# Rotary rotation: nine fp32 permutation products replaced by SBUF-to-SBUF transfers that exchange halves

**Trace summary.** The page is one execution under the profiler, slowest core; times in us unless marked ns, Lnnn a source line. Parts: engine busy times, 40 slices in busy tenths (PEclk is TensorE's granted clock), DMA queues, the critical chain, the costliest instruction groups (busy, mean ns, idle before and its releaser), DMA issues. The chain is left out here.

```text
span 1088.6 us, 16266 instructions
## 1 busy us (share of the span) xinstructions
PE 1061.6 (98%) x5655; PEld 875.3 (80%) x5655; DVE 611.2 (56%) x1365; ACT 473.7 (44%) x1057; POOL 483.3 (44%) x276
## 2 busy tenths in 40 slices
PE   7999999999999999999999999999999999999997
PEld 6888888888878888888888888877788887766775
DVE  6777747667646635512122125446966767644677
ACT  6654346566543431531331333343334444454544
POOL 5786313232436775774575575355222122113230
PEclk9999999999999999999999999999999999999999
DMA  7554431211106154354442543514112011000011
GB/s 219 141 136 131 108 97 49 78 56 52 53 28 207 53 174 155 98 173 136 117 154 93 157 154 98 150 36 100 40 39 68 21 39 50 19 21 10 21 69 78
DMA packets 167157, 100.08 MB, mean 92 GB/s; under 512 B 30424, under 2 KB 160812, under 8 KB 166060
## 3 DMA queue, kind: packets, MB, share of 16 engines
q1 hardware_dynamic: 166924, 99.06, 31.2%
q10 hardware_dynamic: 160, 0.07, 0.0%
HBM read 95.69 MB, written 3.16 MB: 91 GB/s over the span
## 5 line engine op out<-in xcount | busy, mean ns | idle before, releaser
L1259 POOL TENSOR_TENSOR wlo<-stage,whi 128x1024 fp32r<-128x1024 f32 (+1 forms) x105 | 274.1, 2615 | 215.7 <-ACT whi L762 215.3
L2269 PE MATMUL ps<-hhi,whi 128*128 128x512 f32 (+1 forms) x728 | 306.9, 422 | 1.9 <-DVE gated L2030 0.9
L2269 PE MATMUL ps<-hhi,wlo 128*128 128x512 f32 (+1 forms) x728 | 296.6, 407 | 0.0
L2269 PE MATMUL ps<-hlo,whi 128*128 128x512 f32 (+1 forms) x728 | 288.6, 400 | 0.0
L2269 PEld LDWEIGHTS ps<-hhi,whi 128*128 128x128 f32 (+1 forms) x728 | 137.0, 188 | 36.3 <-issue 5.4
L1357 POOL TENSOR_TENSOR wlo<-stage,whi 128x1024 fp32r<-128x1024 f32 (+3 forms) x40 | 73.4, 1837 | 206.0 <-ACT whi L1049 206.0
L762 ACT ACTIVATE whi<-stage 128x1024 fp32r<-128x1024 f32 x104 | 109.7, 1056 | 120.8 <-PE ps L2269 88.7
L2269 PEld LDWEIGHTS ps<-hhi,wlo 128*128 128x128 f32 (+1 forms) x728 | 137.2, 189 | 30.0 <-issue 6.6
L2269 PEld LDWEIGHTS ps<-hlo,whi 128*128 128x128 f32 (+1 forms) x728 | 137.1, 188 | 26.2 <-issue 1.9
L2269 PE MATMUL ps<-ahi,whi 128*128 128x512 f32 x312 | 124.2, 398 | 3.4 <-POOL alo L1309 3.4
L1137 ACT ACTIVATE prob<-ps,aneg 128x128 f32<-128x128 f32 (+1 forms) x96 | 50.7, 528 | 168.9 <-DVE aneg L2061 129.5
(11 more groups left out here) (395 smaller groups left out, 1756.1 us busy)
## 6 DMA issues: line engine op xcount, KB each, us to landing
stage<-dn_w_in SPq DMA_DIRECT2D x32, 512.0 KB, 4.1
stage<-mlp_w_up SPq DMA_DIRECT2D x32, 512.0 KB, 4.6
stage<-mlp_w_down SPq DMA_DIRECT2D x32, 512.0 KB, 4.6
mod_w<-ada_w SPq DMA_DIRECT2D x8, 1536.0 KB, 6.7
stage<-w_in SPq DMA_DIRECT2D x17, 512.0 KB, 3.6
gcrow<-gc_rows SPq DMA_DIRECT2D x16, 256.0 KB, 3.8
stage<-dn_w_out SPq DMA_DIRECT2D x8, 512.0 KB, 3.4
stage<-w_in SPq DMA_DIRECT2D x9, 256.0 KB, 3.1
```

Source lines behind the costliest of these rows:

```text
L1259: pool.tensor_tensor(wlo[:, slot, 0:ks, 0:cols], stage[:, slot, 0:ks, 0:cols], whi[:, slot, 0:ks, 0:cols], ALU.subtract).then_inc(s["w_lo" ...
L2269: mm = pe.matmul(bank, w[:, slot, k - ks[0], 0:width], x[:, k], start=(i == 0), stop=(i == len(todo) - 1))
```

**Timings so far.**

| | us |
|---|---|
| median of three runs | 1091.7 (1089.49 to 1092.17) |
| span of the profiled execution | 1088.6 |
| TensorE (PE) busy | 1061.6 (98%) |
| VectorE (DVE) busy | 611.2 (56%) |
| GpSimd (POOL) busy | 483.3 (44%) |
| ScalarE (ACT) busy | 473.7 (44%) |

**Task.**

```python
# rotary rotation, of every query and key head (64 wide in NSA, 32 wide in MLA)
# first, second = the two halves of the head; angle = position * 10000 ** (-d / half)
# out = [first * cos - second * sin, second * cos + first * sin]
...
qg = rope(q.reshape(B, S, NSA_HEADS, dk), positions)
kb = rope(k_slc.reshape(B, S, G, dk), positions)
kband = band(rope(k_win.reshape(B, S, G, dk), positions))
kc = rope(kc, positions[:, cmp_end])
...
q_rot = rope(q[..., MLA_NOPE_DIM:], positions)
k_rot = rope(k_rope[:, :, None, :], positions)[:, :, 0]
```

**Patch.** The exchange of halves is made by transfers from SBUF to SBUF that ScalarE issues behind its eviction: four of 32 rows for a tile with heads of 64, two of 16 rows for kr, eight of 16 rows for an MLA query tile. They write into one of two buffers (`rsin`, and `rs1`, which is left over from an earlier stage). The sign goes into the frequency from which the sine table is made. VectorE then multiplies that buffer by the sine in place. The fill matmuls keep their number and order. One small product, of the compressed keys, stays and takes a matrix without signs.

```diff
+SWAPS = ROPE + ["up 0", "up 1"]
+SWAP_DMAS = {name: 2 if name == "kr" else 8 if name[0] == "u" else 4 for name in SWAPS}
+SWAP_BUF = {name: n % 2 if n < len(ROPE) else 0 for n, name in enumerate(SWAPS)}
...
+    parts["halves"] = np.eye(P)[i ^ 32]
...
-        f = np.array([inv[(p - first) % width % half] if first <= p < (P if first == 0 else 96) else 0.0 for p in range(P)])
+        f = np.array([inv[p % half] * (-1.0 if p % width < half else 1.0) for p in range(P)])
...
+            def exchange(name, src, free):
+                half = 32 if name in AUXU else MR // 2
+                first, last = (MN, MD) if name == "kr" else (0, P)
+                if free:
+                    after(act, "dve", free)
+                for r in range(first, last, half):
+                    other = first + (r - first ^ half)
+                    act.dma_start(swapped(name)[r:r + half, :], src[other:other + half, :]).then_inc(swap_in[SWAP_BUF[name]], 16)
+            def exchanged(name):
+                act.wait_ge(swap_in[SWAP_BUF[name]], swap_count(name))
...
-                            after(act, "pe", f"rot {last}")
+                            exchanged(last)
...
                 done(act.activation(dst, src, ACT.Copy), f"ev {name}")
+                rope = "kr" if name == "gk" else name
+                if rope in ROPE:
+                    r = ROPE.index(rope)
+                    after(act, "act", f"ev {name}")
+                    exchange(rope, dst, f"post {ROPE[r - 2]}" if r >= 2 else None)
...
                     done(act.activation(qraw[g][:, :], aux_bank(f"q rope {g}"), ACT.Copy), f"ev q rope {g}")
+                    after(act, "act", f"ev q rope {g}")
+                    exchange(f"up {g}", qraw[g], ("post q3", "q ready 3")[g])
...
-                after(dve, "pe", f"rot {name}")
+                dve.wait_ge(swap_in[SWAP_BUF[name]], swap_count(name))
...
-                done(dve.tensor_tensor(rsin[rows_, :], aux_bank(f"rot {name}")[rows_], table[rows_, 2 if name == "kr" else 0], ALU.mult),
+                part = swapped(name)
+                done(dve.tensor_tensor(part[rows_, :], part[rows_, :], table[rows_, 2 if name == "kr" else 0], ALU.mult),
...
-            def rotate(name):
-                x = AUXU.index(name) if name != "kr" else AUXU.index("gk")
-                job = f"rot {name}"
-                job_free(pe, job)
-                after(pe, "act", f"ev {'gk' if name == 'kr' else name}")
-                bank = aux_bank(job)
-                if name == "kr":
-                    mm = pe.matmul(bank[0:MD], K2["rot_m"][MN:MD, 0:MD], raw[MN:MD, x % 3], start=True, stop=True)
-                else:
-                    mm = pe.matmul(bank, K2["rot"], raw[:, x % 3], start=True, stop=True)
-                done(mm, job)
...
-            def project_rot(g):
-                job = f"rot up {g}"
-                job_free(pe, job)
-                after(pe, "act", f"ev q rope {g}")
-                done(pe.matmul(aux_bank(job), K2["rot_m"], qraw[g][:, :], start=True, stop=True), job)
...
-                if i in (5, 17, 21):
-                    rotate(f"q{(5, 17, 21).index(i) + 1}")
...
-                if i - 1 in ROPE_STEP:
-                    project_rot(ROPE_STEP.index(i - 1))
```

More of the change, by code:

```diff
@@ L85 @@
 ROPE = ["ks", "q0", "kr", "kw", "q1", "q2", "q3"]
[L87 to L92, removed]
+SWAPS = ROPE + ["up 0", "up 1"]
+SWAP_DMAS = {name: 2 if name == "kr" else 8 if name[0] == "u" else 4 for name in SWAPS}
+SWAP_BUF = {name: n % 2 if n < len(ROPE) else 0 for n, name in enumerate(SWAPS)}
+JOBS = {"turn vs": ("dve", "post vs"), "turn gate": ("dve", "post gate"), "turn vw": ("dve", "post vw"), "root 1 across": ("act", "ev root 1"), "hidden k": ("dve", "hidden k"),
+        "hidden v": ("dve", "hidden v"), "second layer": ("dve", "block values"),
+        "rotate kc": ("dve", "kc sin"), "block scores 0": ("dve", "scaled 0"),
         "block scores 1": ("dve", "scaled 1"), "latent sums": ("dve", "latent base"), "block turned 0": ("act", "ev block 0"),
@@ L96 @@
         "block values 2": ("dve", "block out 2"), "block values 3": ("dve", "block out 3")}
-JOBS.update({"q rope 0": ("act", "ev q rope 0"), "rot up 0": ("dve", "sin up 0"),
+JOBS.update({"q rope 0": ("act", "ev q rope 0"),
              "q up 0": ("act", "ev q up 0"), "k up 0": ("act", "ev k up 0")})
@@ L148, in shape_constants_2 @@
     parts["cmp_one"] = (seen * 1.0).reshape(P, -1)
[L149 to L158, removed]
+    parts["halves"] = np.eye(P)[i ^ 32]
+    for name, width in (("freq", 64), ("freq_m", 32)):
         half = width // 2
         inv = np.float32(10000.0) ** (-np.arange(half, dtype=np.float32) / np.float32(half))
-        f = np.array([inv[(p - first) % width % half] if first <= p < (P if first == 0 else 96) else 0.0 for p in range(P)])
+        f = np.array([inv[p % half] * (-1.0 if p % width < half else 1.0) for p in range(P)])
         parts[name] = f[:, None]
@@ L279, in build @@
         const2 = sb("const2", [P, max(b for _, b in const2_cols.values())])
-        place[0] += -place[0] % 128
+        place[0] = scratch + 25 * 128
         K2 = {n: const2[:, a:b] for n, (a, b) in const2_cols.items()}
@@ L380, in build @@
         w1_in = [sem(f"w1_in{b}") for b in range(2)]
+        swap_in = [sem(f"swap_in{b}") for b in range(2)]
         tiles = range(KT)
@@ L385, in build @@
             "pe": ["mlp sums", "mlp across", "modulation", "positions turned", "square sums 2", "root 2 across",
-                "rot ks", "turn vs", "rot q0", "turn gate", "rot kr", "rot kw", "turn vw", "square sums 1",
-                "root 1 across", "rot q1", "hidden k", "hidden v", "rot q2", "second layer", "rotate kc", "rot q3",
+                "turn vs", "turn gate", "turn vw", "square sums 1",
+                "root 1 across", "hidden k", "hidden v", "second layer", "rotate kc",
                 "block scores 0", "block scores 1", "latent sums", "block turned 0", "block turned 1",
                 "latent root 0", "latent root 1", "block values 0", "block values 1", "block values 2",
[1 row of a table removed]
[1 row of a table added]
                 "latent values 2", "latent values 3", "q up 1", "k up 1", "turned 0", "turned 1", "turned 2",
[1 row of a table removed]
[1 row of a table added]
                 "turned 6", "oC0", "oC1", "oC2", "oC3", "oC4", "oC5", "turned 7 0", "oC6", "oC7", "oD0 0", "oD1 0",
@@ L519, in value_bank, with swapped, swap_count @@
             return 7 if i < N_STEPS - 2 else 2 + i % 2
+        def swapped(name):
+            return (rsin, rs1)[SWAP_BUF[name]]
+        def swap_count(name):
+            return 16 * sum(SWAP_DMAS[m] for m in SWAPS[:SWAPS.index(name) + 1] if SWAP_BUF[m] == SWAP_BUF[name])
         def rope_rows(h):
@@ L1183, in jobs @@
                         after(act, "pool", "cos up 0")
+                        exchanged("up 0")
                     done(act.activation(v_mla[:, c, :], aux_bank(f"latent values {c}"), ACT.Copy), f"latent values {c}")
@@ L1904, in rotated @@
                     for g in range(2):
-                        ins = dve.tensor_tensor(dst[group(g), g], rcos[group(g), :], rsin[group(g), :], ALU.add)
+                        ins = dve.tensor_tensor(dst[group(g), g], rcos[group(g), :], part[group(g), :], ALU.add)
                     done(ins, f"post {name}")
                 else:
-                    done(dve.tensor_tensor(dst[rows_], rcos[rows_, :], rsin[rows_, :], ALU.add), f"post {name}")
+                    done(dve.tensor_tensor(dst[rows_], rcos[rows_, :], part[rows_, :], ALU.add), f"post {name}")
             def turned_rows(b, name):
@@ L2144, in jobs @@
                     g = ROPE_STEP.index(i - 2)
-                    after(dve, "pe", f"rot up {g}")
-                    done(dve.tensor_tensor(rsin[:, :], aux_bank(f"rot up {g}"), table[:, 2], ALU.mult), f"sin up {g}")
+                    dve.wait_ge(swap_in[SWAP_BUF[f"up {g}"]], swap_count(f"up {g}"))
+                    part = swapped(f"up {g}")
+                    done(dve.tensor_tensor(part[:, :], part[:, :], table[:, 2], ALU.mult), f"sin up {g}")
                 if i in (57, 58, 59, 65, 77, 78, 79, 82):
@@ L2152, in jobs @@
                     r = group(1 - h % 2)
-                    done(dve.tensor_tensor(qm[r, h % 4], rcos[r, :], rsin[r, :], ALU.add), f"q ready {h}")
+                    done(dve.tensor_tensor(qm[r, h % 4], rcos[r, :], swapped(f"up {h // 4}")[r, :], ALU.add), f"q ready {h}")
                 if i in (69, 70):
@@ L2784, in rotate_kc @@
                 after(pe, "dve", "kc")
-                done(pe.matmul(aux_bank("rotate kc")[:, 0:2 * NCP], K2["rot"], ktmp[:, 0].rearrange("p g n -> p (g n)"),
+                done(pe.matmul(aux_bank("rotate kc")[:, 0:2 * NCP], K2["halves"], ktmp[:, 0].rearrange("p g n -> p (g n)"),
                                start=True, stop=True), "rotate kc")
@@ L2903, in _ @@
             some2(6)
-            rotate("ks")
             some2(4)
             turn("vs")
```

(12 more changed lines are left out.)

**Estimate beforehand.** TensorE was taken to bound the kernel around the rotations: 7.7 us of products plus a vanished 1.6 us wait gave 9.3 us, less some 2.3 us, so 7 us less: 1084.7 us, range 1081.5 to 1091.5.

**Outcome.**

| | before | after |
|---|---|---|
| median, us | 1091.01 (1089.4 to 1092.17, 5 runs) | 1110.56 (1109.32 to 1114.19, 5 runs) |
| span of the profiled execution, us | 1088.6 | 1107.5 |
| TensorE busy, us | 1061.6 | 1062.3 |
| TensorE not busy, us (span less busy) | 27.0 | 45.2 |

What follows compares the result with a forecast made beforehand.

Steps and rivals of the forecast that it cites:

- the eviction ahead of the first transposes: At ks and q0, ScalarE's issues delay the eviction that the transposes of vs wait for; most of 1 to 2 us.
- the new waits of TensorE: Over the whole kernel, 1 to 2 us of added TensorE waiting, mostly behind the first evictions (ks, q0).
- the sum: Whole kernel: 9.3 us to be had less some 2.3 us, so 7 us less.
- the price of an issue: On ScalarE, as long as SyncE's 0.37 us: 1.5 us for four, 3.0 us for eight, during which no exponential starts.
- the slack behind it: TensorE, two steps behind the exponentials, takes up most of VectorE's possible 1 to 2 us wait at q1 to q3.
- nine products of 0.85 us: Rotation products removed from TensorE: 7.7 us, with the vanished 1.6 us wait at "up 1" at most 9.3 us.
- Their landing time, 2.0 us: A 64 KB transfer between SBUF tiles lands in 2.0 us; exchange about 3.5 us after eviction, 5.0 us for MLA queries.
- the halves of "up 0": Eviction ends at 927.55, exchange at about 932.6, before VectorE comes to its sine at 933.14: no wait.
- The far end of the forecast: Issues and late landings delay the softmax chain 1.5 us at nine places, 13.5 against 7.7 saved: 1097 us; chance slower 0.09.

**Why the prediction was wrong.**

The forecast was 1084.7 us, 7 us less; measured were 1110.6 us, 19.5 us more. The mechanism that cost the time, issues that hold ScalarE ahead of the softmax chain, stood in the prediction, and so did one of the places, the eviction ahead of the first transposes. The step that failed is its size: the new waits of TensorE were put at 1 to 2 us (the sum took off 2.3), and TensorE stood 18.2 us longer than before, 45.2 us not busy against 27.0. Two things made that term too small, the price of an issue and the slack behind it. The clock, which fell at the new waits, was no term of the sum; and the gain set against them, nine products of 0.85 us or 7.7 us, was not to be had in full either.

**The main cause.** ScalarE issues the 42 transfers itself, in its own order of work, and stands for about 0.6 us at each: 2.5 us at a tile of four, 5.0 us at a tile of eight, 24.9 us in all. Exponentials, evictions and splits that are ready wait behind them, and TensorE waits for those: 4.0 us at each of the two MLA query tiles ("up 0" and "up 1"), 3.2 us at the first tiles and 2.3 us at the third attention step behind them, 1.5 to 1.8 us at the query tiles q1 and q3. Two runs show it from both sides. With the same transfers issued by SyncE the kernel took 1091.3 us, beside 1090.2 us of the kernel before. With all nine products kept and only the issues added to ScalarE, moving under 1 KB each and waited for by nobody, it took 1110.9 us. So neither the bytes, nor the landing, nor VectorE's wait for it made the 19.5 us.

**The price of an issue was taken from the wrong row.** The prediction used the 0.37 us of a weight load that SyncE issues. The issues of the change take 0.61 us in the median. The trace of the kernel before held a closer neighbour, four copies from one SBUF tile to another that SyncE issues before the MLA steps (count: least, median, largest ns):

```profile
L746 SPq DMA_DIRECT2D km<-krT x4: 590/592/612, 906.6 to 908.5; - x4
```

Their landing time, 2.0 us, was used, and held; their issue time, 0.59 us, stood in the same trace and was not used. It would have made 1.5 us into 2.4 and 3.0 into 4.7, and the halves of "up 0" would have come about 1 us after VectorE wanted them, where the prediction had no wait. With the issues on SyncE VectorE went on 6.9 us after the eviction, not 5.0, and had waited 2.1 us; in the changed kernel nobody waited for the halves there, because the softmax ahead of them was later still.

The Trainium skill, page "DMA: Bandwidth & Descriptors", section "Issuing engines are not separate DMA queues", says that issuing from several engines only saves the sequencer's time to start a transfer, and that this time "is usually small relative to the DMA itself". The trace agrees on the size only loosely, 0.61 us of issue beside 2.0 to landing; and the two runs show that the sequencer's time was what the choice of the engine was about: SyncE instead of ScalarE was worth 19 us. The Trainium skill, same page, section "Rules for kernel authors", advises to coalesce many small transfers into one large one; no run here tried that, but the issue time was the same for 64 KB and for less than 1 KB, so it is the number of issues that was paid for.

**The slack was taken as larger than it is.** TensorE works two attention steps behind the exponentials, and this was to absorb most of a delay. A step is about 3 us long, and the matmuls of the next projection that fill its gaps run out: at "up 0" TensorE had nothing left 1.5 us after VectorE's maximum was ready and 1.7 us before the issues ended, and stood 4.0 us in all, since a tanh, a split and two activations of the softmax still came between. Only the 2.5 us of issues at the query tile q2 were mostly covered (0.4 and 0.9 us of waits left). At "up 1" the first work behind the issues was not an exponential but the split of the mixed attention output, on which TensorE's next fill matmuls hung; the prediction priced the exponentials alone.

**The clock was left out.** At the new stalls TensorE ran at 1.2 GHz for a time: the mean granted clock was 0.83 in the 10 us around the first tiles, 0.83 at "up 0" and 0.67 around the stall at "up 1", with matmuls 0.43 us apart instead of 0.23. So nine products fewer left TensorE's busy time where it was, 1062.3 against 1061.6 us. No run separates the clock from the waits. The profiles allow an estimate: with the issues on SyncE the same matmuls kept TensorE busy for 1056.0 of 1089.8 us, so of the 17.7 us by which the changed kernel's span is longer some 6 are slower matmuls and some 11 are waits. It rests on one execution of each, and on ends of matmuls that the profile models.

**Not all that TensorE was spared lay on the path.** The prediction counted nine products at 0.85 us. The four ahead of the attention did leave TensorE that much earlier: with the issues on SyncE, TensorE came to attention step 0 3.6 us sooner. But ahead of step 0 the chain of VectorE and GpSimd that rotates ks, q0, kr and kw ends last, and it became longer: the sine of kr took 1.78 us instead of 0.69, the additions behind it took longer as well, and VectorE reached the first mask of the attention 3.7 us later. TensorE's head start went into a wait of 3.9 us and a stretch at a mean clock of 0.72. With the four early tiles back on products, steps 0 to 4 stood where they stood before, which bears this out in the trace; its median, 1091.0 us against 1092.0 of the kernel before, does not separate the two, and whether the five later products gain anything stays open: the interval of the ratio is 0.9985 to 1.0011.

**The far end of the forecast had the mechanism, not the size.** The way to the slower side was the softmax chain held up at all nine places by 1.5 us each, to 1097 us. The losses were not even: the steps at the two MLA tiles alone added 5.0 and 5.7 us, waits and lower clock together and the spared product already taken off.

**What to carry to other kernels.**

A transfer that an engine issues itself is work of that engine: count the issues, price one by the nearest kind of transfer in the trace, and look at what stands behind them in its program. If that engine carries a chain that TensorE follows by a step or two, put the issues on an engine that has nothing urgent behind them. And before TensorE time is counted as gain, ask stretch by stretch whether TensorE or another chain ends last there, since work moved off TensorE can lengthen that chain.

**What the runs showed of the hardware.**

The issue time did not depend on size: the median was 612 ns for 64 KB, 32 KB and 0.4 to 0.9 KB on ScalarE, and 591 ns on SyncE. It depended on the kind of transfer: SyncE's weight loads of 256 KB from HBM took 0.37 us in the kernel before.

VectorE's multiplication by the sine took 0.69 us with one operand in PSUM, also beside GpSimd's product of 1.30 us for the same tile (kr, kernel before). With both operands in SBUF it took 1.78 us at kr with the issues on SyncE, beside the same product of GpSimd, and 0.68 us at "up 0" of the changed kernel, where GpSimd was idle. At kw, with the issues on SyncE, it took 0.68 us and GpSimd's product beside it 1.83 us. The Trainium skill, page "SBUF — State Buffer", section "SBUF: two separate sides", says that a VectorE operation with two SBUF inputs and a GpSimd operation that reads SBUF exclude each other for the whole instruction; these rows agree with that, and no run here isolates it.
